# Sparse attention scored by head pairs, with masks first and the gate chunks between pairs

## The edit

Instead of one kind of a head pair at a time, both kinds are scored by one matmul for each head and query half, with the keys of both kinds as its moving operand. The four masks of a pair are written first and the scores are added to them. The scores of a pair take all four banks 2 to 5, and TensorE begins the next pair's masks when ScalarE has freed all four. A row maximum covers both kinds. The exponentials of kind 0 come at the step of the scores (for the first pair those of kind 1 too) and otherwise those of kind 1 come at the step of the odd transposes. One gate chunk moves ahead of the first scores, weighings of two units stand together, and the order of the output rows changes (six of the eight rows of the third output panel ahead of the last rows of the first).

```diff
+            def masks(tag, j):
+
+                for r in range(2):
+                    begin(f"{tag}W{r}_{j}", 2 + r)
+                    begin(f"{tag}D{r}_{j}", 4 + r)
+                for b, w in ((2, T), (3, T), (4, P), (5, P)):
+                    diagonal = ps[b][:, 0:2 * w].rearrange("p (k s) -> p k s", k=2)[:, :, w - P:w]
+                    pe.matmul(diagonal, IDB[:, :], NGB[:, :].unsqueeze(1).to_broadcast([P, 2, P]),
+                              start=True, stop=True, skip_group_check=True)
+
+            def scores_of_kinds(tag, j, q, keys):
+
+                for n, w, b, name in ((1, T, 2, "W"), (0, P, 4, "D")):
+                    for r in range(2):
+                        h = slice(64 * r, 64 * r + 64)
+                        ins = pe.matmul(ps[b + r][:, 0:2 * w].rearrange("p (k s) -> p k s", k=2),
+                                        q[h, n * P:(n + 1) * P], keys[h, :, r, 0:w], start=False, stop=True,
+                                        tile_position=(64 * r, 0), skip_group_check=True)
+                        done(f"{tag}{name}{r}_{j}", ins)
...
                     product(f"oss{g}_{l}", 5 + g, 512, ones, SQ[:, g * 512:(g + 1) * 512])
                 todo(("o_norm",))
+                gate_chunk()
                 drained(pe, f"qr1_{l}")
                 drained(pe, f"kr_{l}")
                 for n in range(NT):
                     drained(pe, f"vv{n}_{l}")
                 pe.wait_ge(gates_ready, l + 1)
 
-                def unit(u):
-                    kind, j = u % 2, u // 2
-                    scores(f"n{l}", u, QR[:, j * T:(j + 1) * T], kz[:, kind, :, j // 2, :])
-                    todo(("scores", u))
-
-                unit(0)
+                def pair_scores(j):
+
+                    scores_of_kinds(f"n{l}", j, QR[:, j * T:(j + 1) * T], kz[:, :, :, j // 2, :])
+                    todo(("scores", j))
+
+                masks(f"n{l}", 0)
+                pair_scores(0)
+                todo(("gate_tanh",))
                 gate_chunk()
                 pe.wait_ge(cp_ready, l + 1)
                 begin(f"ct_{l}", 7)
...
-                out_banks = (2, 3, 4, 5)
+                out_banks = (0, 2, 3, 5)
...
-                for u in range(8):
-                    todo(("normalise", u))
-                    if u < 7:
-                        unit(u + 1)
-                    gate_chunk()
-                    if u == 0:
-                        todo(("gate_tanh",))
-                    if u in (2, 3):
-                        todo(("mix", u - 2))
-                    if u in (4, 6):
-                        todo(("nsa_gate", u // 2 - 2))
-                    if u > 5:
-                        output_rows(u - 6, range(0, 4))
-                    if u > 0:
-                        weigh(u - 1)
+                def turned(u):
                     turn(f"n{l}", u, pidx + u)
                     todo(("turned", u))
-                    if u == 5:
-                        todo(("mixed",))
-                for g in range(2):
-                    output_rows(g, range(4, 6))
+
+                gate_chunk()
+                todo(("normalise", 0))
+                todo(("normalise", 1))
+                masks(f"n{l}", 1)
+                pair_scores(1)
+                turned(0)
+                gate_chunk()
+                turned(1)
+                todo(("normalise", 2))
+                todo(("mix", 0))
+                todo(("normalise", 3))
+                gate_chunk()
+
+                masks(f"n{l}", 2)
+                weigh(0)
+                weigh(1)
+                pair_scores(2)
+                turned(2)
+                todo(("mixed_high", 0))
+                gate_chunk()
+                turned(3)
+                todo(("normalise", 4))
+                todo(("mixed_low", 0))
+                todo(("mix", 1))
+                todo(("normalise", 5))
+                todo(("mixed_high", 1))
+                todo(("mixed_low", 1))
+                gate_chunk()
+                todo(("nsa_gate", 0))
+
+                masks(f"n{l}", 3)
+                weigh(2)
+                weigh(3)
+                todo(("on_half",))
+                todo(("mixed_high", 2))
+                pair_scores(3)
+                todo(("mixed_low", 2))
+                turned(4)
+                output_rows(0, range(0, 4))
+                turned(5)
+                todo(("normalise", 6))
+                todo(("nsa_gate", 1))
+                todo(("normalise", 7))
+                output_rows(0, range(4, 6))
+
+                weigh(4)
+                weigh(5)
+                turned(6)
+                output_rows(1, range(0, 4))
+                turned(7)
+                output_rows(1, range(4, 6))
+                weigh(6)
                 weigh(7)
                 todo(("on",))
-                output_rows(2, range(0, 4))
-                for g in range(2):
+                output_rows(2, range(0, 6))
+                for g in range(3):
                     output_rows(g, range(6, 8))
...
 
-                two_chunks(f"wo_{l}_3", out_banks[3], ("wo3", l))
+                for ks in (range(0, 6), range(6, ND)):
+                    output_rows(3, ks)
...
+            def exps_of_kind(tag, j, k, pair):
+
+                act.wait_ge(nmax_ready, pair + 1)
+                if j > 0:
+                    full(act, f"{tag}B{2 * (j - 1) + k}")
+                for n, name in ((1, "W"), (0, "D")):
+                    for r in range(2):
+                        w, i = (n + 1) * P, 4 * k + 2 * n + r
+                        ins = f(probs[k][n][:, r, :], bank(f"{tag}{name}{r}_{j}")[:, k * w:(k + 1) * w], ACT.Exp,
+                                bias=NM[:, i:i + 1], accum_out=SM[:, i:i + 1])
+                        if k == 1:
+                            ins.then_inc(free(f"{tag}{name}{r}_{j}"), 1)
+                if k == 0:
+                    ins.then_inc(exps_ready, 1)
...
                     elif step == "scores":
-                        exps(f"n{l}", arg[0], 8 * l + arg[0])
+                        j = arg[0]
+                        for k in range(2) if j == 0 else range(1):
+                            exps_of_kind(f"n{l}", j, k, 4 * l + j)
                     elif step == "turned":
-                        turned_copies(f"n{l}", arg[0], 8 * l + arg[0])
+                        u = arg[0]
+                        if u % 2 == 1 and u < 7:
+                            exps_of_kind(f"n{l}", u // 2 + 1, 1, 4 * l + u // 2 + 1)
+                        turned_copies(f"n{l}", u, 8 * l + u)
...
-                    if (not held or (step, *arg) == ("turned", 6)) and not parts_out and (not in_units or step == "turned"):
+                    if not parts_out and (not in_units or step == "turned" and arg[0] % 2 == 1):
                         split_high(place, len(SPLIT_KEYS) if kv_in else SPLIT_NO[("hz1", l)])
...
+            def row_max_of_kinds(tag, j):
+
+                for n, name in ((1, "W"), (0, "D")):
+                    for r in range(2):
+                        full(dve, f"{tag}{name}{r}_{j}")
+                    b, w = fills[f"{tag}{name}0_{j}"][0], (n + 1) * P
+                    both = PS[:, 512 * b:512 * (b + 2)].rearrange("p (r s) -> p r s", r=2)[:, :, 0:2 * w]
+                    ins = V.tensor_reduce(NM[:, :].rearrange("p (k n r) -> p n r k", k=2, n=NT)[:, n],
+                                          both.rearrange("p r (k s) -> p r k s", k=2), AX_X, ALU.max, negate=True)
+                ins.then_inc(nmax_ready, 1)
...
-                drained(dve, f"{tag}S1_{u}")
+                if gate is None:
+                    drained(dve, f"{tag}S1_{u}")
+                elif bb == 0:
+                    dve.wait_ge(exps_ready, pidx // 2 + 1)
+                else:
+                    for name in ("W0", "W1", "D0", "D1"):
+                        drained(dve, f"{tag}{name}_{u // 2}")
...
                     elif kind == "o_norm":
-                        row_max(f"n{l}", 0, 8 * l)
...
-                    elif kind == "scores" and arg[0] > 0:
-                        row_max(f"n{l}", arg[0], 8 * l + arg[0])
+                    elif kind == "scores":
+                        row_max_of_kinds(f"n{l}", arg[0])
```

More of the change, by code:

```diff
@@ L963, in weigh @@
                            close=f"on{u // 4}_{l}" if u % 4 == 3 else None)
-                    if u == 3:
-                        todo(("on_half",))
-                out_banks = (2, 3, 4, 5)
+                out_banks = (0, 2, 3, 5)
                 def output_rows(g, ks):
@@ L980, in output_rows @@
                             ins = product3(ps[b][:, j * T:(j + 1) * T], [t[:, k, j * P:(j + 1) * P] for t in parts(key)],
-                                           (xh3[:, k, :], xl3[:, k, :]), k == 0 and j == 0, True,
-                                           skip_group_check=True)
+                                           tuple(t[:, k * T:(k + 1) * T] for t in ((GH, GL) if k < 4 else (XH, XL))),
```

(24 more changed lines are left out.)

## What the kernel has to compute

```python
# per layer, 8 query heads of 64 over 2 key/value heads
o_slc = softmax(q_rope @ k_sl.T * scale, causal) @ v_sl     # kind 0
o_win = softmax(q_rope @ k_wn.T * scale, causal) @ v_wn     # kind 1: window 512 > T
o_nsa = g0 * o_cmp + g1 * o_slc + g2 * o_win                # o_cmp over 15 compressed keys
y_nsa = o_nsa * silu(nz)
h = h + concat([y_hg, y_nsa]) @ w_out                       # y_hg: gated by hgo and hz
h = h + sigmoid(rmsnorm(h) @ w_pg) * (p @ w_pp)
```

## The kernel as it stood

| what | before |
|---|---|
| time, median of 3 | 1008.69 us |
| profiled execution, span | 1007.8 us |
| PE busy, share of the span | 982.2 us, 97% |
| DVE busy; ACT busy | 756.2 us, 75%; 617.9 us, 61% |
| chain that ended last, share of PE; DVE; ACT | 77%; 11%; 5% |
| window 121 to 181 us (first attention): PE, DVE, ACT busy | 60.00, 41.60, 40.84 us |
| window 328 to 388 us (second attention): PE, DVE, ACT busy | 60.00, 41.98, 40.45 us |
| granted TensorE clock in both windows | 1.00 |
| one gate chunk, first matmul to the next instruction | 2.9 us |
| one unit, from its value product to the next unit's (146.72 to 152.38 us) | 5.66 us |

### One profiled run, no edit

How to read it: one execution, slowest core, us unless ns; L and a number is a source line. 1 busy time by engine, 2 the same in 40 slices (tenths; PEclk the granted TensorE clock), 3 DMA queues, 4 the chain that set the end, 5 groups by cost and what they waited for, 6 DMA issues and landing times.

```text
span 1007.8 us, 18967 instructions
## 1 busy us (share of the span) xinstructions
PE 982.2 (97%) x7714; PEld 884.8 (88%) x7714; DVE 756.2 (75%) x1152; ACT 617.9 (61%) x918; POOL 6.9 (1%) x17
## 2 busy tenths in 40 slices
PE   7999999999999999999999999999999999999997
PEld 6997888899988889999998999999987898888886
DVE  7968686688666774897779776768876498777775
ACT  5744785577446764778457655556655476656564
POOL 2000000000000000000000000000000000000000
PEclk9999999999999999999999999999999999999999
DMA  9655522284637212745655655556473156656541
GB/s 306 196 157 168 168 85 84 77 258 127 176 115 245 87 59 84 251 135 169 209 168 167 207 171 201 174 200 185 126 251 126 43 168 209 209 168 206 168 166 43
DMA packets 143359, 164.02 MB, mean 163 GB/s; under 512 B 6302, under 2 KB 129832, under 8 KB 143288
## 3 DMA queue, kind: packets, MB, share of 16 engines
q1 hardware_dynamic: 142408, 161.97, 50.1%
q10 hardware_dynamic: 464, 0.93, 0.2%
q0 software_dynamic: 416, 0.12, 0.1%
HBM read 161.95 MB, written 1.05 MB: 162 GB/s over the span
## 4 chain that ended last, share of the span: by engine, by line
PE 77%; DVE 11%; ACT 5%; issue 4%; DMA 2%; SPq 0%; DVEq 0%; ACTq 0%
PE ps L481 16%; PE ps L482 15%; PE ps L483 15%; PE ps L1204 13%; PE ps L1202 7%; DVE panels_low L1935 3%; ACT panels_high L1318 3%; PE ps L655 2%; DVE squares L1898 2%; DVE input_parts L1894 1%; PE ps L691 1%; PE ps L762 1%; PE ps L591 1%; DMA forget_key<-in_x 1%; DVE squares L1982 1%
## 5 line engine op out<-in xcount | busy, mean ns | idle before, releaser
L1935 DVE TENSOR_TENSOR panels_low<-panels,panels_high 128x2048 fp32r<-128x2048 f32 (+1 forms) x145 | 327.6, 2262 | 112.8 <-ACT panels_high L1318 112.6
L1318 ACT CAST panels_high<-panels 128x2048 fp32r<-128x2048 f32 (+1 forms) x145 | 273.0, 1885 | 57.6 <-PE ps L483 40.4
L481 PE MATMUL ps<-input_parts,panels_low 128*128 128x256 f32 x928 | 269.8, 291 | 4.5 <-DVE input_parts L1894 1.8
L482 PE MATMUL ps<-input_parts,panels_high 128*128 128x256 f32 x928 | 262.5, 283 | 0.0
L483 PE MATMUL ps<-input_parts,panels_high 128*128 128x256 f32 x928 | 262.5, 283 | 0.0
L1204 PE MATMUL ps<-input_parts,panels_high 128*128 128x512 f32 x608 | 214.0, 396 | 0.0
L481 PEld LDWEIGHTS ps<-input_parts,panels_low 128*128 128x128 f32 x928 | 177.6, 191 | 11.0 <-issue 6.1
L482 PEld LDWEIGHTS ps<-input_parts,panels_high 128*128 128x128 f32 x928 | 177.9, 192 | 0.1
L483 PEld LDWEIGHTS ps<-input_parts,panels_high 128*128 128x128 f32 x928 | 177.7, 191 | 0.0
L1202 PE MATMUL ps<-input_parts,panels_low 128*128 128x256 f32 x608 | 170.9, 281 | 0.7 <-DVE panels_low L1935 0.7
L1204 PEld LDWEIGHTS ps<-input_parts,panels_high 128*128 128x128 f32 x608 | 114.3, 188 | 26.2
(11 more groups left out here) (343 smaller groups left out, 1641.6 us busy)
## 6 DMA issues: line engine op xcount, KB each, us to landing
panels<-in_ffn_up SPq DMA_DIRECT2D x44, 1024.0 KB, 5.1
panels<-in_w_in SPq DMA_DIRECT2D x29, 1024.0 KB, 6.2
panels<-in_ffn_down SPq DMA_DIRECT2D x22, 1024.0 KB, 4.9
panels<-in_mix_w_in SPq DMA_DIRECT2D x20, 1024.0 KB, 5.2
panels<-in_w_out SPq DMA_DIRECT2D x8, 1024.0 KB, 5.3
panels<-in_w_pg SPq DMA_DIRECT2D x8, 1024.0 KB, 5.4
panels<-in_mix_w_out SPq DMA_DIRECT2D x8, 1024.0 KB, 5.7
panels<-in_w_in SPq DMA_DIRECT2D x6, 512.0 KB, 5.7
```

Of the source, the lines that this page charges most:

```text
L481: pe.matmul(dst, w[1], x[0], start=start, stop=False if not kw else True, **kw)
L482: pe.matmul(dst, w[0], x[1], start=False, stop=False if not kw else True, **kw)
L1318: nc.scalar.copy(high_slots[slot][:, 0:size], raw[n % SLOTS][:, 0:size]).then_inc(high_ready, 1)
L1935: V.tensor_tensor(low_slots[slot][:, 0:size], raw[n % SLOTS][:, 0:size], high_slots[slot][:, 0:size].bitcast(F32), ALU.subtract).then_inc( ...
```

## On the chip

The kernel now needs 1.4% more time.

The kernel takes 1022.48 us, the median of four runs (1021.59 to 1023.61), against 1008.93 us before, which is the median of four, one run more than in the table above. The ratio is 1.0135, 95% interval 1.0123 to 1.0147. It is slower by 13.6 us. The prediction of 1015 us had the sign right and the time outside its range of 1005 to 1021.

What follows compares the result with a forecast made beforehand. The prediction took TensorE to bound the attention stretch, with slack on ScalarE and VectorE. Its terms, -6 + 8 + 3 + 3 = +8 us, were shaded to +6, giving 1015 us, range 1005 to 1021.

Steps and rivals of the forecast that it cites:

- the mechanism: Before the second masks: cast and low part delay the first row maximum and eight exponentials; TensorE stands about 4 us a layer.
- the stand's price: Loss one, the largest: TensorE's stand before the second masks, about 4 us a layer, counted as 8 us in all.
- The gain: Attention pairs: longer score passes and fewer changes between kinds of matmul save about 6 us over eight pairs.
- a saving of 0.43 us: Scores of a pair: half as many, longer passes take about 1.28 us instead of 1.71 us, if two heads' passes overlap.
- the allowance of 2.4 us: Attention pairs: fewer changes between kinds of matmul, put at 0.3 us a pair over eight pairs.
- The fourth output panel: Loss two: its cast and low part take 4.6 us against 2.9 us of work left, about 1.4 us a layer, 3 us.
- The odd transposes: Loss three: one 2.9 us chunk cannot cover over 3.5 us of work; 0.5 us for each of three, two layers, 3 us.
- The shading: Last step of the sum: the terms' total of +8 us was lowered to +6 us.

Runs made afterwards that it cites:

- the kernel without the two largest stands: The changed kernel with the nz1 panel's low part after the first row maximum and the old order of output rows: 1008.90 us, ratio to before 1.0004.

## Review

### Why the change made the kernel slower, and the prediction too low

**The main cause.** A chunk of gate matmuls moved ahead of the first scores completes gate hz0 early, and at that step VectorE and ScalarE split the next free weight panel. ScalarE's cast ended at 128.4 us and VectorE's 2.29 us low part at about 130.6 us, while scores that had been ready since 126 us waited. Row maximum, eight exponentials and then the masks of the next pair came late, and TensorE, which had been busy all the time, stood 3.83 us in each layer. Making this low part behind the row maximum, with nothing else changed, took the time from 1022.5 to 1011.5 us: 11 of the 13.6 us are this one step in VectorE's order, with the lower clock that the stand brought. The prediction named the mechanism and its size (about 4 us a layer).

**What the prediction left out: the clock behind the stand.** It priced the stand at its length. The granted clock was 1.00 ahead of it, fell while TensorE stood, and was 0.50 (1.2 GHz) for 4.9 us behind it, and there the scores took 2.86 us where the next pair's took 1.49 us. With the stand filled by nine matmuls whose results nobody reads and nothing else changed, the clock stayed at 1.00 and a layer became 1.9 and 2.3 us shorter, while the masks behind it started as late as before. Counting a short stand that this uncovered, 0.40 us a layer, the clock costs 2.3 to 2.7 us a layer, about 5 us in the profiled execution. That execution had the lowest clock of the four; by the medians (1022.5 and 1019.9 us) the price is about 3.4 us. The Trainium skill, page "TensorE: Matmul & The Clock Gate", section "Part 1: The HAM clock gate", says that the array runs at 1.2 GHz once TensorE has gone idle; this trace agrees, with 0.50 at the end of 3.83 us without a matmul. The shorter stands of this kernel (1.06 and 1.55 us) left the clock at 1.00. The step that failed is this one: the stand's price was taken as its length alone, and without the clock's 3 to 5 us the time would have lain inside the range.

**The gain, 6 us in the prediction, was 4 us.** A layer without the two largest stands took 63.47 us, 0.44 us less than 63.91 before, with 1.54 us of stands at odd transposes still in it: the gain is 2.0 us a layer. The mis-sized term is the scores. The prediction took 1.28 us for a pair, a figure that no row had given, and a saving of 0.43 us; they took 1.49 us against 2 x 0.86 us before, a saving of 0.22 us, 1.8 us in all. One kind took 0.86 us, two took 1.49 us, so if a block's time is a fixed part and a part for each kind, the work of a kind is 0.63 us and each block of scores costs 0.23 us once. Two kinds in one block save that once. This split is worked out from the two times and was not tried by itself. The length of the passes does not matter: with each kind scored by its own matmuls in the same block, sixteen passes of half the length took 1.51 us. The other 2.2 us are the remainder, against the allowance of 2.4 us for fewer changes between kinds of matmul, and were not tried by themselves either. The traces show where they lie, each from its first start to the next instruction: the transposes of a pair take 1.20 us where they took 1.62, the value products 1.51 where they took 1.62, and a gate chunk 2.95 where it took 3.04; the masks give nothing, at 0.54 us where they took 0.30. Counted by starts, which make each of the stands 0.16 us longer, the gain is 4.9 us. The Trainium skill, page "TensorE: Matmul & The Clock Gate", section "Part 3: Packing small matmuls", says that small matmuls placed in different tiles of the array run at the same time. The times agree: four full-array float32 passes of 256 columns take 0.95 us (147.89 to 148.84 us), by which the 3072 columns of a pair's passes would take 2.85 us one after another, and they take 1.49.

**The fourth output panel: right.** The prediction had TensorE wait here because six of the third panel's rows stand ahead of the first panel's last rows, which leaves 2.9 us of work for a cast and a low part that take 4.6 us. Predicted 1.4 us a layer, measured 1.55 against 0.16 us; with the old order of rows back the time fell by 2.6 us.

**The odd transposes: right in sum.** The prediction had row maximum, four exponentials and a copy outlast one chunk by 0.5 us three times. Predicted 1.5 us a layer; measured 1.30 us in the changed kernel and 1.54 us once the large stand no longer covered the first. The three are not alike, 0.24, 0.24 and 1.06 us, so that the sum is close is in part luck: before the third, VectorE is busy with the output's inputs and starts the row maximum at 163.52 us, 0.6 us behind the end of the scores, where at the second it starts 0.2 us ahead of it. This was read from the traces and not tried by itself.

**The shading.** The terms gave +8 us, and the forecast went to +6 for no reason in the rows. Without that it would have been 1017 us, still 5.5 us below 1022.5. The terms as measured in the profiled execution are -4 for the gain, +7.7 for the stand, +5 for the clock, +2.8 for the panel and +2.6 for the odd transposes: +14.1 us, which the two layers show. The gain is in effect what is left once the others are taken, so the sum's agreement is no proof of it; the kernel without the two largest stands gives the same 4 us.

### What to carry to other kernels

When a piece of work moves across the start of a stage, look at what the other engines have tied to its completion: here it was a panel split of 4.2 us in front of a 1.8 us reduction that everything waited for. Price a stand of a saturated TensorE by its length and by the granted clock behind it. And before merging matmuls to hold one operand, compare the time of a block with its columns: where only a fixed part is saved, that part times the number of blocks is all there is.

### What the runs showed of the hardware

- In a stand of 3.83 us the granted clock fell, between 133.5 and 134.5 us, to 0.50; it was 0.50 for 4.9 us of work behind the stand and then 1.00 again. In and after stands of 1.06 and 1.55 us it stayed at 1.00. Float32 matmuls whose results nobody reads held it at 1.00 in both layers.
- Float32 scores with a contraction of 64 in two halves of the array fit 0.63 us per 768 columns and 0.23 us per block, whether in passes of 128 and 256 columns (0.86 us for one kind, 1.51 us for two) or of 256 and 512 (1.49 us for two).
- A lower clock shows as busy time and not as a wait: the 4 us gained and the 5 us lost to the clock nearly cancel in PE's busy time, which reads 982.2 us before and after.
